# 1024-column projection jobs, one column half of the array for each 512, and half-panel pieces between the solve's levels

## Chip, cores and metric

One Trainium2 chip, 8 cores, one program on each. Core c computes the last 64 of 64·(c+1) tokens, so all cores do the same amount of work. The metric is device time in microseconds of the slowest core, as the median of several runs. There is no communication between cores.

Names used: PE is TensorE, "PEld" its weight loads, DVE is VectorE, ACT is ScalarE, POOL is GpSimd, SP is SyncE, which issues nearly all DMAs. PSUM has 8 banks of 128 partitions x 512 float32.

## The reference

One layer of a hybrid encoder, 512 tokens, width 1024, float32:

```
h    = RMSNorm(x)
proj = h @ w_in            -> q (1024) | k, v (128 each) | rwkv r, k, v (1024 each) | low-rank w, a (64 each), g (160) | gates (2 x 1024)
A    = sliding-window attention(q, k, v), 16 query heads, 2 key heads, window of 2 chunks of 64, sinks, relative bias
B    = RWKV-7 time mixing (state per head 64 x 64, delta rule), group norm, bonus, output gate
m    = sigmoid(gate_A) * (A @ w_branch[0]) + sigmoid(gate_B) * (B @ w_branch[1])
x    = x + RMSNorm(m @ w_out)
y    = x + RMSNorm(relu(RMSNorm(x) @ w_up)^2 @ w_down)      with w_up 1024 x 4096, w_down 4096 x 1024
```

## The kernel before

**Stages**, in the order of PE's program: 17 slabs of the k, v and low-rank projections over all 512 tokens, with split operands (up to some 147 us of the profile); keys, values and the first half of the query projection; scores of the RWKV chunks; second half of the query projection, low-rank gate (`GD_J`) and r projections (`R_J`); the triangular solve of four pairs of chunk blocks in 24 units; the output-gate matmuls; the state recurrence over 8 chunks; the second branch (`BB_J`), the output projection (`OUT_J`), and the feed-forward `UP_J` and `DOWN_J`.

**Jobs and panels.** From the query projection on, each projection is done for the core's own 64 tokens as a list of *jobs* of 512 output columns (`jobs`, 25 of them; the constants `Q_J` to `DOWN_J` are the first job of each kind). A job reads its weights in *panels*: `PK = 2` slabs of 128 rows x 512 columns up to the first branch (512 KB), `PKT = 4` slabs in the tail from `BB_J` on (1 MB). `panel_mm(n, q0, q1)` does the matmuls of panel n for the column quarters q0 to q1: the 64 tokens are the stationary operand (128 x 64), the weights stream. Even slabs add into partitions 0 to 63 of PSUM bank 6 or 7 (by the job's parity), odd slabs into partitions 64 to 127, so that neighbouring matmuls sit in different column halves of the array. A float32 matmul appears in the trace as two records; a PE transpose as one.

**After a job**, ACT copies the bank into `ytmp` (`evict(j)`, semaphore `job_ev`), and PE's `combine(j)` adds the two halves and turns the result round: four matmuls with `ytmp` as the stationary operand and `fold` (two stacked 64 x 64 identities) as the moving one, into half of bank 5 (or bank 1 for `LATE_HALF`), where feature columns stand on partitions. `FREE_BEFORE[j]` says how many times bank 5 must have been released (`cmb_free`). `run(...)` puts a job's combination behind the first panels of the next job.

**Panel buffers.** The first 44 panels go through a ring of 4 buffers: SP issues panel n once PE has finished panel n-4 (`panel_mm` semaphore). The tail's 40 panels of 1 MB use 18 buffers in memory that earlier stages release; from the 19th on, each waits for the panel that had its buffer.

**The units.** `units` lists (pair of chunk blocks, level k, stream s) with k = 0 to 5. For k < 5 `level(u)` runs 32 small matmuls (64 x 64 for k < 3, 64 x 32 and 32 x 32 for k = 3 and 4; 64 records); DVE (and ACT for k of 3 and 4) then updates the operands of the same stream's next level. For k = 5 there are two runs of 32 matmuls (`PS<-XX,RA`) and copies into `UL`. Between and inside these runs PE executes `piece(i)`: the panels of jobs `GA_J + 1` to `BA_J + 1` (second half of gate A, gate B, first branch), the first panel of a job whole, the other three in four quarters of 128 columns each. `n_parts` gives the pieces of a unit (2, or 4 for k of 4 and 5); they are 65 slots in all, of which the last 64 belong to the units and the first stands ahead of level 0. `GA_J` itself is done whole before that. `attention(u)` adds the attention's matmuls at chosen units. ACT mirrors the slots in `jobs_done`, where it evicts jobs and computes the gates' tanh from bank 5.

Of the kernel before, what the change touches and what calls it, by code (L numbers as in the profile page):

```python
# [24 lines left out]
P = 128  # L25
T = 512
# [38 lines left out]
FREE_BEFORE = [0, 0, 1, 2, 3, 4, 4, 5, 5, 6, 6, 7, 7, 8, 8, 9, 9, 10, 10, 11, 11, 12, 12, 13, 13]  # L65
# [4 lines left out]
def build(nc, xT, w_in, cols, sinks, onehot, rel_bias, wdec, waaa, wgate, w_br, w_out, w_up, w_down, out):  # L70
# [183 lines left out]
    for src, c0, n, kcs, lhs in (  # L254
            (win_s, Q0, 2, KC, lambda kc: hown[:, kc, CH:]), (win_s, GD0, 0, KC, lambda kc: hown[:, kc, CH - 1:]),
            (win_s, R0, 2, KC, lambda kc: hown[:, kc, CH - 1:]), (win_s, G0, 4, KC, lambda kc: hown[:, kc, CH:]),
            (wbr_s[0], 0, 2, KC, lambda kc: yA[:, kc, :]), (wbr_s[1], 0, 2, KC, lambda kc: yB[:, kc, :]),
            (wout_s, 0, 2, KC, lambda kc: gB[:, kc, :]), (wup_s, 0, 8, KC, lambda kc: hf[:, kc, :]),
            (wdn_s, 0, 2, KF, lambda kc: f[:, kc, :])):
# [38 lines left out]
    def _(sp):  # L298
# [5 lines left out]
        def panel(n):  # L304
# [19 lines left out]
            sp.dma_start(buf[:, :, 0:ncol], src[:, k:k + pk, c0:c0 + ncol]).then_inc(arrived, 16)  # L324
# [163 lines left out]
    def _(pe):  # L488
# [14 lines left out]
        def panel_mm(n, q0=0, q1=4):  # L503
# [124 lines left out]
        run(Q_J, last=False)  # L628
# [1006 lines left out]
```

## Time and profile before

| | |
|---|---|
| runs, median (lowest to highest) | 470.77 us (468.28 to 475.44), 3 runs |
| profiled execution, device time | 470.47 us |
| its span on the slowest core, core 3 | 468.7 us |
| spans of the eight cores | 456.6 to 468.7 us |
| busy: PE, DVE, ACT, POOL | 404.2, 240.6, 172.8, 47.5 us |
| mean granted clock of PE on core 3 | 0.920 |
| read from HBM | 78.22 MB |

Times of rows are microseconds from the first instruction of the span, on core 3. The granted clock is a share of 2.4 GHz; its two levels are 1.2 and 2.4 GHz, so a mean of 0.75 over a stretch stands for half of it at either. A matmul's end is modelled, so costs are best read from the start of one group to the start of the next.

### The profile page before, as it was taken

To read this page: it belongs to the slowest core of one execution; us is meant where nothing else is said; L and a number is where in the kernel's file an instruction comes from. 1 tells how busy PE (TensorE), PEld (TensorE's weight loads), DVE (VectorE), ACT (ScalarE), POOL (GpSimd) and SP (SyncE) were. 2 spreads that over 40 slices of the span, in tenths; PEclk is the share of its full clock that TensorE was granted. 3 is DMA by queue.
4 is the path that set the end of the run, shared out by engine and by line. 5 is a ranking of instruction groups with operands and counts; after the bars stand their busy time and mean duration, and the time that the engine had idled before them with its cause. 6 is when DMAs were issued, how large, how long until landed. Compare 5 with 4: busy or idle time off the path is not lost.

```text
span 468.7 us, 10030 instructions; the slowest of 8 cores (456.6 to 468.7 us)
## 1 busy us (share of the span) xinstructions
PE 404.2 (86%) x4342; PEld 263.4 (56%) x4342; DVE 240.6 (51%) x415; ACT 172.8 (37%) x340; POOL 47.5 (10%) x93
## 2 busy tenths in 40 slices
PE   0299899979999996997898989998877986999994
PEld 0066777656766663346567766786755542444332
DVE  2686776764883899994852461235633224000003
ACT  3636454563434231044284162247860111121001
POOL 8111010111110020141000000002120000000000
PEclk9999999979999997998999595979995895999998
DMA  7844749312301717675356252399993898999800
GB/s 201 197 82 99 172 84 274 89 46 48 89 0 26 202 23 209 208 218 181 118 152 186 73 157 54 118 318 333 306 357 98 251 295 305 300 339 308 306 0 22
DMA packets 61244, 80.21 MB, mean 171 GB/s; under 512 B 7632, under 2 KB 29552, under 8 KB 61200
## 3 DMA queue, kind: packets, MB, share of 16 engines
q1 hardware_dynamic: 58272, 77.31, 55.5%
q10 hardware_dynamic: 2928, 2.26, 2.7%
q8 instruction: 34, 0.56, 0.5%
q14 instruction: 10, 0.08, 0.1%
HBM read 78.22 MB, written 1.05 MB: 169 GB/s over the span
## 4 chain that ended last, share of the span: by engine, by line
PE 73%; DVE 10%; ACT 9%; issue 5%; DMA 3%; SPq 0%; DVEq 0%; ACTq 0%
PE PS L530 27%; PE PS L493 17%; PE PS L545 6%; PE PS L693 5%; PE PS L781 2%; ACT UV L1158 2%; PE PS L652 2%; ACT SV L1147 2%; DMA xs<-xT 2%; DMA ring<-w_in 1%; PE PS L868 1%; PE PS L869 1%; PE PS L600 1%; DVE XX L1449 1%; PE PS L852 1%
## 5 line engine op out<-in xcount | busy, mean ns | idle before, releaser
L493 PE MATMUL PS<-r1h,whi 128*128 128x512 f32 x136 | 56.9, 419 | 10.5 <-DVE r1l L1226 6.0
L493 PE MATMUL PS<-r1l,whi 128*128 128x512 f32 x136 | 55.4, 407 | 0.0
L493 PE MATMUL PS<-r1h,wlo 128*128 128x512 f32 x136 | 55.2, 406 | 0.0
L530 PE MATMUL PS<-ring,hown 128*64 128x128 f32 (+3 forms) x252 | 49.7, 428 | 4.7 <-DMA ring<-w_in 4.7
L912 ACT ACTIVATE ytmp<-PS 128x512 f32<-128x512 f32 (+2 forms) x25 | 14.6, 582 | 104.9 <-PE PS L530 96.5
L493 PEld LDWEIGHTS PS<-r1h,whi 128*128 128x128 f32 x136 | 26.9, 198 | 25.2 <-issue 18.8
L530 PE MATMUL PS<-panel,hf 128*64 128x512 f32 x128 | 31.4, 639 | 1.7 <-issue 1.7
L530 PEld LDWEIGHTS PS<-ring,hown 128*64 128x64 f32 (+1 forms) x252 | 18.1, 143 | 23.4 <-issue 19.7
L493 PEld LDWEIGHTS PS<-r1h,wlo 128*128 128x128 f32 x136 | 27.0, 198 | 6.1
L493 PEld LDWEIGHTS PS<-r1l,whi 128*128 128x128 f32 x136 | 27.1, 199 | 5.3
L545 PEld LDWEIGHTS PS<-fold,ytmp 128*128 128x128 f32 x176 | 22.7, 203 | 11.7 <-issue 9.7
L530 PE MATMUL PS<-panel,f 128*64 128x512 f32 x128 | 28.1, 595 | 0.0
L545 PE MATMUL PS<-fold,ytmp 128*128 128x64 f32 x176 | 25.4, 294 | 0.7 <-ACT ytmp L912 0.7
L1565 DVE TENSOR_TENSOR f<-rl 128x512 f32<-128x512 f32 x4 | 2.8, 692 | 41.2 <-ACT rl L1193 41.2
L1236 DVE TENSOR_TENSOR wlo<-raw,whi 128x1024 fp32r<-128x1024 f32 x17 | 20.8, 1223 | 0.6 <-ACT whi L905 0.6
L1529 DVE TENSOR_REDUCE ssq<-sqo 128x64 f32<-128x256 f32 x6 | 3.4, 589 | 34.0 <-ACT sqo L1200 25.7
L530 PEld LDWEIGHTS PS<-panel,hf 128*64 128x64 f32 x128 | 9.4, 146 | 18.1 <-issue 17.7
L905 ACT ACTIVATE whi<-raw 128x1024 fp32r<-128x1024 f32 x17 | 17.9, 1051 | 2.7 <-DMA raw<-w_in 2.7
L530 PEld LDWEIGHTS PS<-panel,f 128*64 128x64 f32 x128 | 8.9, 137 | 16.8 <-issue 16.6
L1479 DVE TENSOR_TENSOR SV<-PS,S 64x256 f32<-64x256 f32 x28 | 11.8, 421 | 12.7 <-PE PS L852 12.0
L955 ACT ACTIVATE t_kS<-PS,par 128x512 f32<-128x512 f32 x8 | 5.5, 690 | 34.2 <-PE PS L493 34.2
L1099 ACT ACTIVATE bk<-bk,wc 128x128 f32<-128x128 f32 x56 | 17.8, 389 | 0.7 <-issue 0.3
(236 smaller groups left out, 715.8 us busy)
## 6 DMA issues: line engine op xcount, KB each, us to landing
ring<-w_in SPq DMA_DIRECT2D x32, 512.0 KB, 5.8
panel<-w_up SPq DMA_DIRECT2D x16, 1024.0 KB, 15.3
panel<-w_down SPq DMA_DIRECT2D x16, 1024.0 KB, 15.2
raw<-w_in SPq DMA_DIRECT2D x17, 512.0 KB, 5.5
ring<-w_br SPq DMA_DIRECT2D x8, 512.0 KB, 3.7
panel<-w_br SPq DMA_DIRECT2D x4, 1024.0 KB, 8.6
panel<-w_out SPq DMA_DIRECT2D x4, 1024.0 KB, 16.7
xs<-xT SPq DMA_DIRECT2D x4, 512.0 KB, 8.2
```

The source lines that it names most:

```text
L493: r = mm(bank(bank_), w[:, n % 2, kc, :], x[:, kc, :], start=(kc == 0 and k == 0), stop=(kc == KC - 1 and k == 2))
L530: r = mm(acc[rows, cs], lhs(kc), buf[:, i, cs], start=(kc < step), stop=(kc >= kcs - step and q1 == 4))
L545: r = mm(bank(1 if j in LATE_HALF else 5)[0:m, c0:c0 + CH], ytmp[j % 2][0:k, i:i + m], rhs, start=True, stop=True)
L652: r = mm(ps[64 * o:64 * o + 64, c0:c0 + P], atl[64 * e:64 * e + 64, m, P * C + CH * o:P * C + CH * o + CH], bk[64 * e:64 * e + 64, m, 2 * ...
L693: r = mm(bank(2 * s + o)[c0:c0 + n, n * i:n * i + n], lhsT, rhs, start=True, stop=True)
L781: r = mm(bank(2 * i, 2)[cols_, CH * h:CH * h + CH], RA[2 * pair + i][rows, h, cols_], XT[rows, 2 * pair + i, h, :], start=True, stop=True)
L905: A(whi[:, n % 2], raw[:, n % 2], ACT.Copy).then_inc(S("w_hi"), 1)
L912: A(ytmp[j % 2][0:k, 0:ncol], bank(6 + j % 2)[0:k, 0:ncol], ACT.Copy).then_inc(S("job_ev"), 1)
L1099: A(bk[:, m, c, :], bk[:, m, c, :], ACT.Copy, scale=wc[:, m, c:c + 1]).then_inc(S("bk_sc"), 1)
L1147: A(SV[c % 2][64:128].rearrange("p (n two) j -> p n two j", two=2)[:, :, odd, :], v_bank(c)[64 * odd:64 * odd + 64].rearrange("p (n j) -> ...
L1236: TT(wlo[:, n % 2], raw[:, n % 2], whi[:, n % 2].bitcast(F32), SUB).then_inc(S("w_lo"), 1)
L1479: TT(SV[(c + 1) % 2][0:64, h:h + 4, :], group(g, hh), S2[0:64, g, 4 * hh:4 * hh + 4, :], A_) \
```

## The change

The query, both gate, first-branch and up projections become jobs of 1024 columns (`PAIRS`), 17 jobs in all. A panel of such a job holds half as many slabs, each 1024 columns wide, in the same bytes and the same buffers (`panel_view`). For each slab `panel_mm` runs two matmuls with the same 64 tokens: the first 512 columns into partitions 0 to 63, the second 512 into partitions 64 to 127. The two halves of the bank now hold different columns, complete, so `combine` has nothing to add: four PE transposes of 128 x 128, written to both halves of bank 5 at once, in place of twice four fold matmuls. One eviction replaces two.

Between the levels the pieces are halves of a panel (256 columns of each 512) instead of quarters. There are 35 slots: the three first ones, whole panels of gate A's second half, stand ahead of level 0; the other 32 belong to the units, one each, or two for k of 4 and 5. A piece comes after a level's last matmul (for k = 4 also in its middle, once in the stream s = 0), and after a run at k = 5. The query projection's first four panels run where its first job ran, the other four where the second did.

```
-Q_J, GD_J, R_J, GA_J, GB_J, BA_J, BB_J, OUT_J, UP_J, DOWN_J = 0, 2, 3, 5, 7, 9, 11, 13, 15, 23
-NJOB = 25
+Q_J, GD_J, R_J, GA_J, GB_J, BA_J, BB_J, OUT_J, UP_J, DOWN_J = 0, 1, 2, 4, 5, 6, 7, 9, 11, 15
+NJOB = 17
+PAIRS = (Q_J, GA_J, GB_J, BA_J, *range(UP_J, DOWN_J))
...
-    job_pk = [PK if j < BB_J else PKT for j in range(NJOB)]
+    job_pk = [(PK if j < BB_J else PKT) // (2 if j in PAIRS else 1) for j in range(NJOB)]
...
+    def panel_view(j, buf):
+        return buf[:].rearrange("p a b -> p (a b)").rearrange("p (k n) -> p k n", n=2 * T) if j in PAIRS else buf
...
-    n_parts = [4 if k >= 4 else 2 for _, k, _ in units]
-    job_slots = 1 + 4 * (KC // PK - 1)
-    n_slots = job_slots * (BB_J - GA_J - 1)
-    unit_slot = [n_slots - sum(n_parts[u:]) for u in range(len(units) + 1)]
+    n_parts = [2 if k >= 4 else 1 for _, k, _ in units]
+    GA_SPLIT = first_panel[GA_J] + KC // 2
+    slots, slot_range = [], {}
+    for j in (GA_J, GB_J, BA_J):
+        start = len(slots)
+        for n in range(max(GA_SPLIT, first_panel[j]), first_panel[j + 1]):
+            whole = n in (first_panel[j], GA_SPLIT, GA_SPLIT + 1, GA_SPLIT + 2)
+            slots += [(n, 0, 4)] if whole else [(n, 0, 2), (n, 2, 4)]
+        slot_range[j] = (start, len(slots))
+    unit_slot = [len(slots) - sum(n_parts[u:]) for u in range(len(units) + 1)]
...
             elif j == UP_J:
-                pe.wait_ge(S("hf"), p + 1)
+                pe.wait_ge(S("hf"), pk * p // 4 + 1)
...
+            if j in PAIRS:
+                for i in range(pk):
+                    kc = pk * p + i
+                    for half in range(2):
+                        r = mm(acc[64 * half:64 * half + 64, P * q0:P * q1], lhs(kc),
+                               panel_view(j, buf)[:, i, T * half + P * q0:T * half + P * q1], start=(kc == 0),
+                               stop=(kc == kcs - 1 and q1 == 4))
+                if q1 == 4:
+                    r.then_inc(S("panel_mm"), 1)
+                return
...
+            if j in PAIRS:
+                for i in range(4):
+                    r = tr(bank(5).rearrange("p (two i t) -> p two i t", two=2, i=4)[:, :, i, :],
+                           ytmp[j % 2][:, P * i:P * i + P], ident[:])
+                r.then_inc(S("comb_mm"), 1)
+                return
...
-                    if behind is not None and i == min(KC // job_pk[j], 4) - 1:
+                    if behind is not None and i == (1 if j >= BB_J else 3):
                         combine(behind)
...
-        run(Q_J, last=False)
+        for n in range(KC // 2):
+            panel_mm(n)
...
         def piece(i):
-            j, i = GA_J + 1 + i // job_slots, i % job_slots
-            n = first_panel[j]
-            if i == 0:
-                panel_mm(n)
-                return
-            if i == 1:
-                combine(j - 1)
-            panel_mm(n + 1 + (i - 1) // 4, (i - 1) % 4, (i - 1) % 4 + 1)
+            for j in (GB_J, BA_J):
+                if i == slot_range[j][0] + 1:
+                    combine(j - 1)
+            panel_mm(*slots[i])
...
-                if x % part == part - 1 and ((k, s) != (4, 1) or x in (7, 31)):
-                    for i in range(x // part if (k, s) != (4, 1) else x // 16, x // part + 1):
+                if x % part == part - 1 and ((k, s) != (4, 1) or x == 31):
+                    for i in range(x // part if (k, s) != (4, 1) else 0, x // part + 1):
                         piece(unit_slot[u] + i)
...
-        run(Q_J + 1, behind=Q_J)
+        for n in range(KC // 2, KC):
+            panel_mm(n)
+        combine(Q_J)
...
-        for n in range(ga + 1, ga + 4):
+        for n in range(ga + 1, GA_SPLIT):
...
-                        if x % 16 == 15 and (s, hh, x) != (1, 1, 15):
-                            for i in range(x // 16 if (s, hh) != (1, 1) else 0, x // 16 + 1):
-                                piece(unit_slot[u] + 2 * hh + i)
+                    piece(unit_slot[u] + hh)
...
-        pe.wait_ge(S("job_ev"), BA_J + 1)
+        pe.wait_ge(S("job_ev"), GB_J + 1)
...
-        combine(BA_J + 1)
+        combine(BA_J)
```

ACT's evictions, gates and waits follow the new job numbers; the second eviction of each of these jobs is gone.

## Rows read from the trace of the kernel before

**Rows 1.** The chain that ended last: its shares by engine.

```profile
PE 73%; DVE 10%; ACT 9%; issue 5%; DMA 3%; SPq 0%; DVEq 0%; ACTq 0%
```

**Rows 2.** Waits in 212 to 301 us, PE's and DVE's: total, times, longest us.

```profile
DVE UL L1430 <- PE PS L781: 15.8, 8, 3.4
...
PE PS L693 <- issue: 4.8, 3, 1.9
```

**Rows 3.** Timeline of PE, 244 to 253 us: start, duration, records as x.

```profile
244.45 1.08 PE L530 MATMUL PS<-ring,hown 128*64 128x512 f32 x4
245.46 0.69 PE L781 MATMUL PS<-XX,RA 64*64 64x64 f32 x32
246.08 1.10 PE L545 MATMUL PS<-fold,ytmp 128*128 128x64 f32 x8
247.12 0.44 PE L530 MATMUL PS<-ring,hown 128*64 128x128 f32 x4
247.48 0.69 PE L781 MATMUL PS<-XX,RA 64*64 64x64 f32 x32
...
251.40 1.16 PE L781 MATMUL PS<-XX,RA 64*64 64x64 f32 x64
252.49 0.66 PE L530 MATMUL PS<-ring,hown 128*64 128x128 f32 x8
```

**Rows 4.** Timeline of PE in the state recurrence: four transposes and what follows.

```profile
318.30 0.66 PE L818 MATMUL PS<-ident,bk 128*128 128x128 f32 x4
318.79 0.38 PE L823 MATMUL PS<-ident,vb 128*128 128x128 f32 x2
```

**Rows 5.** Timeline of DVE: first and last of a run without gaps.

```profile
224.19 1.78 DVE L1449 TENSOR_TENSOR XX<-PS,XX 64x256 f32<-64x256 f32 x4 [1.04 <-PE PS L693]
...
235.67 0.81 DVE L1440 COPY Q<-PS 32x256 f32<-32x256 f32 x2
```

**Rows 6.** Timeline of PE ahead of level 0; in brackets idle time and releaser.

```profile
184.40 9.19 PE L530 MATMUL PS<-ring,hown 128*65 128x512 f32 x16 [3.98 <-DMA ring<-w_in]
...
209.35 1.08 PE L530 MATMUL PS<-ring,hown 128*64 128x512 f32 x4 [0.36 <-DMA ring<-w_in]
212.02 0.69 PE L693 MATMUL PS<-XX,Asc 64*64 64x64 f32 x32 [1.59 <-ACT XX L1052]
```

**Rows 7.** SP's issues of line 324 in 206.5 to 210 us.

```profile
L324 SPq DMA_DIRECT2D ring<-w_in x3: 368/368/368, 207.3 to 209.0; - x3
...
DMA to landing us min/median/max: 5.4/5.9/6.4
```

**Rows 8.** DMA issues: count, KB each, median us to landing.

```profile
ring<-w_br SPq DMA_DIRECT2D x8, 512.0 KB, 3.7
...
wg<-wgate ACTq DMA_DIRECT2D x1, 512.0 KB, 3.6
```

**Rows 9.** Timeline of PE behind the output-gate matmuls.

```profile
307.79 1.97 PE L545 MATMUL PS<-fold,ytmp 128*128 128x64 f32 x8
309.55 1.06 PE L818 MATMUL PS<-ident,bk 128*128 128x128 f32 x4
310.41 0.64 PE L823 MATMUL PS<-ident,vb 128*128 128x128 f32 x2
```

**Rows 10.** The chain in order of time, feed-forward part: start, us.

```profile
402.54 3.58 PE PS L530 x16
406.13 1.04 PE PS L545 x8
...
449.80 10.47 PE PS L530 x48
```

**Rows 11.** Busy time by stretch; then granted clock, DMA share, GB/s.

```profile
253.00:279.00 26.00, 24.32 (x654) 18.00 (x650) 13.70 (x33) 9.58 (x33) 0.00 (x0) 0.80 0.37 106
279.00:301.00 22.00, 20.18 (x460) 14.14 (x458) 5.05 (x11) 7.11 (x18) 0.94 (x1) 0.69 0.32 98
```

**Rows 12.** The same view, late feed-forward.

```profile
440.00:446.00 6.00, 6.00 (x30) 2.01 (x28) 0.00 (x0) 0.60 (x1) 0.00 (x0) 1.00 0.63 238
```

More of the change, by code:

```diff
@@ L254, in build @@
     for src, c0, n, kcs, lhs in (
[L255 to L258, printed above, removed]
+            (win_s, Q0, 1, KC, lambda kc: hown[:, kc, CH:]), (win_s, GD0, 0, KC, lambda kc: hown[:, kc, CH - 1:]),
+            (win_s, R0, 2, KC, lambda kc: hown[:, kc, CH - 1:]), (win_s, G0, 2, KC, lambda kc: hown[:, kc, CH:]),
+            (wbr_s[0], 0, 1, KC, lambda kc: yA[:, kc, :]), (wbr_s[1], 0, 2, KC, lambda kc: yB[:, kc, :]),
+            (wout_s, 0, 2, KC, lambda kc: gB[:, kc, :]), (wup_s, 0, 4, KC, lambda kc: hf[:, kc, :]),
             (wdn_s, 0, 2, KF, lambda kc: f[:, kc, :])):
-        jobs += [(src, c0 + T * i, T if n else GDN, kcs, lhs) for i in range(max(n, 1))]
+        for i in range(max(n, 1)):
+            width = 2 * T if len(jobs) in PAIRS else T if n else GDN
+            jobs.append((src, c0 + width * i, width, kcs, lhs))
     assert len(jobs) == NJOB
-    job_pk = [PK if j < BB_J else PKT for j in range(NJOB)]
+    job_pk = [(PK if j < BB_J else PKT) // (2 if j in PAIRS else 1) for j in range(NJOB)]
     first_panel = [sum(jobs[i][3] // job_pk[i] for i in range(j)) for j in range(NJOB + 1)]
@@ L323, in panel @@
                 sp.wait_ge(S("panel_mm"), n - len(tail) + 1)
[L324 removed]
+            sp.dma_start(panel_view(j, buf)[:, :, 0:ncol], src[:, k:k + pk, c0:c0 + ncol]).then_inc(arrived, 16)
         sp.dma_start(par[:, 0:NCOL], cols).then_inc(S("par_in"), 16)
@@ L537, in combine @@
             after(pe, "cmb_free", FREE_BEFORE[j])
+            if j in PAIRS:
[4 more added lines that the diff above has]
+                return
             ncol = jobs[j][2]
             k = job_rows[j]
-            both = ((ident[0:k, 1:k], 0), (ident[0:k, 0:k - 1], 1)) if j in SHIFT_JOBS else ((fold[:], (j + 1) % 2 if j > GD_J else j % 2),)
+            both = ((ident[0:k, 1:k], 0), (ident[0:k, 0:k - 1], 1)) if j in SHIFT_JOBS else ((fold[:], (j + 1) % 2),)
             for rhs, half in both:
@@ L911, in evict @@
             after(act, "comb_mm", j - 1)
+            ncol = min(ncol, T)
             A(ytmp[j % 2][0:k, 0:ncol], bank(6 + j % 2)[0:k, 0:ncol], ACT.Copy).then_inc(S("job_ev"), 1)
@@ L1022, in _ @@
         A(bank(0, 2), XS0[:].rearrange("p q r c -> p (q r c)"), ACT.Copy).then_inc(S("xs_in"), 1)
-        evict(Q_J + 1)
-        act.wait_ge(S("comb_mm"), Q_J + 2)
+        evict(Q_J)
+        act.wait_ge(S("comb_mm"), Q_J + 1)
         A(q[:], v8(bank(5)), ACT.Copy).then_inc(S("q_ev"), 1)
@@ L1059, in gate @@
         def gate(dst, h_bias, j):
-            act.wait_ge(S("comb_mm"), j + 2)
+            act.wait_ge(S("comb_mm"), j + 1)
             for m in range(KC):
                 A(dst[:, m, :], v8(bank(5))[:, m, :], ACT.Tanh, scale=0.5, bias=col(h_bias, m)).then_inc(S("gate_t"), 1)
-        evict(GA_J)
         def attention(u):
@@ L1082, in jobs_done @@
         def jobs_done(i0, i1):
-            for j in range(GA_J + 1, BB_J):
-                start = job_slots * (j - GA_J - 1)
-                if j in (GB_J, BA_J) and i0 <= start + 1 < i1:
+            for j in (GA_J, GB_J, BA_J):
+                start, end = slot_range[j]
+                if j > GA_J and i0 <= start + 1 < i1:
                     gate(*((gA, H_GB0, GA_J) if j == GB_J else (gB, H_GB1, GB_J)))
@@ L1090, in jobs_done @@
                     act.sem_inc(S("cmb_free"), 1)
-                if i0 < start + job_slots <= i1:
+                if i0 < end <= i1:
                     evict(j)
@@ L1188, in _ @@
         for u in range(4):
-            evict(UP_J + 2 * u)
-            evict(UP_J + 2 * u + 1)
-            act.wait_ge(S("comb_mm"), UP_J + 2 * u + 2)
+            evict(UP_J + u)
+            act.wait_ge(S("comb_mm"), UP_J + u + 1)
             after(act, "f", u - 1)
@@ L1453, in _ @@
         TT(bvb[:], bvb[:], wide("ln_b"), A_).then_inc(S("bvb"), 1)
-        dve.wait_ge(S("comb_mm"), BA_J + 2)
+        dve.wait_ge(S("comb_mm"), BA_J + 1)
         dve.wait_ge(S("gate_t"), KC)
```

6 lines of the change are left out of this document (2 added, 4 removed).

## The prediction, made before the change was run

> **What bounds the kernel now.** I read the chain of work that ended last, then the waits by engine, then, for the stretch that the change touches most, the timelines of TensorE (PE), VectorE (DVE), ScalarE (ACT) and the queue of SyncE. Nearly three quarters of the chain is PE's [rows 1], so work taken from PE counts unless something else is late at that place. Three stretches matter. The first is the 24 units of the triangular solve (six levels k for two pairs of chunks, two streams s each), which run from 212 to 301 us. Between the units PE runs the gate and branch projections in pieces. Which engine is late there? DVE idles for PE, in one group alone for 15.8 us, and PE's own largest wait there is 4.8 us put down to "issue", that is, to nothing that the trace shows [rows 2]. So PE sets the pace of the stage as a whole. The second is the feed-forward up projection, 392 to 430 us, where PE works without a gap. The third is what lies between the units and the state recurrence: the output-gate matmuls and one last combination.
>
> **Prices.** All of one core at the full clock, start of one group to start of the next [rows 3]: a quarter piece (two 128-column matmuls, four records) 0.36 us; a whole panel of two 512-column matmuls 1.01; a fold combination of one 512-column job 1.04; half a level, 32 records, 0.62, so 1.24 for a level cut in two; a run of 64 records in one go 1.09. Every cut in a run thus costs 0.15. Four PE transposes of 128 columns, which is what the new combination of a 1024-column job consists of, take 0.49 in the state stage [rows 4], where four fold matmuls would take 1.04.
>
> A **half piece** (two 256-column matmuls) does not occur. It costs no less than a quarter piece (0.36, if loading the weights sets its pace) and no more than two of them (0.72). On the line between 128 columns (0.36) and 512 (1.01) it is 0.58, and I take that.
>
> **Part 1: pieces in the units.** Before, the 24 units hold 60 quarter pieces, 4 whole panels and 5 folds: 21.6 + 4.0 + 5.2 = 30.8 us. After, they hold 30 half pieces, 2 whole panels and 2 transposing combinations: 17.4 + 2.0 + 1.0 = 20.4. That takes off 10.4. Pieces now stand behind a level and no longer in its middle: 16 units of k < 4 and 6 of the 8 runs at k = 5 lose a cut, 22 x 0.15 = 3.3. Together PE loses 13.7 us of work here.
>
> Not all of it can be cashed. Units 0 to 7 hold 15 quarters, a whole panel and two folds (8.5) and will hold 7 halves, a whole panel and a transposing combination (5.6); with 8 cuts at 0.15 that is 4.1 of the 13.7. But there the softmax shares DVE with the level updates: from 224.19 to the copies at 235.67 DVE works back to back and the next level waits for those copies [rows 5]. So PE's 4.1 buys only an earlier start of that DVE run. I count it against the loss of part 2. In units 12 to 17 the update of a unit takes DVE 1.78 us [rows 5], 3.56 for two, against 2 x (1.09 + 0.58) = 3.34 on PE: DVE becomes the pace by about 0.2 per level, 0.6 for three. Units 8 to 23 then give 13.7 - 4.1 - 0.6 = **9.0**. Bounds: 2.6, if only the folds go there (three of 1.04 against one of 0.49) and waits take the rest; 13.7, if units 0 to 7 pay too.
>
> **Part 2: more before the first level.** To make room, seven whole gate panels now precede level 0, where five did. The fifth ended its start row at 209.35, after a wait for its DMA, and level 0 began at 212.02, after a wait of 1.59 for ACT's last copy of the transposed solve [rows 6]. On SyncE's queue the next three panels wait for their ring slot, are issued from 207.3 to 209.0 and take 5.4 to 6.4 us to land [rows 7]: the sixth lands near 212.7 and the seventh near 214.1. A panel takes 1.01, so level 0 starts near 215.1, **3.1 later**. Queued behind that wait on PE are level 0, the combination of the gate job and the first attention scores; DVE waits for them. Bounds: 0, where the wait for the copies is already longer (those of other cores differ), to 3.1. Against it stand the 4.1 of units 0 to 7, partly lost to DVE. I take the net of units 0 to 7 and this delay as 0, with -1 to +3.1.
>
> Those panels arrive in 4 KB runs where they came in 2 KB ones. In the trace 512 KB took 3.7 us to land in 2 KB runs (branch weights) and 3.6 in 4 KB runs (low-rank gate weights) [rows 8], so the sum gives longer runs nothing. The Trainium skill (Perfetto Trace Analysis, DMA Optimizations) holds that going from 2 KB to 4 KB can improve throughput a great deal. By that rule the delay of part 2 could vanish and the sum would end 3 us lower; the trace does not agree so far.
>
> **Part 3: after the units.** The output-gate matmuls are unchanged; their wait is now for an eviction that is long done. The combination behind them ran at the lower clock, 1.76 us for a fold, and the transposes behind it took 0.86 [rows 9]: **0.9** off.
>
> **Part 4: the up projection.** A 512-column job is 3.58 us of matmuls and 1.04 of fold [rows 10]. A 1024-column job has the same matmuls twice (two per 128 rows, alternating between the column halves of the array as now), so 7.16, and one transposing combination. Eight folds become four: 8 x 1.04 - 4 x 0.49 = **6.4** off. Bounds: 4.1, if a transposing combination costs as much as a fold, to 6.4. Is anything late next? The combination stands two panels behind its job, 3.6 us, and hides the eviction and its wait; without that cover it would add about 0.7 a job. The DMA queue must still deliver: the last down panel lands in the window 440 to 446, the last in which DMA engines move anything, for 0.63 of it [rows 12], so near 444, while PE starts that panel at 449.80 + 5/6 x 10.47 = 458.5 [rows 10]. The 14 us of slack shrink to about 8, since the issue of the down panels follows the start of the up projection. No loss.
>
> **Edits with no effect.** The query projection keeps its matmuls; its combination now waits for the one eviction (it used to run behind another fold), and its two folds of 1.04 become 0.49 plus that wait. Either way PE then waits 3.98 for a panel of the next job [rows 6], which hides it; with that cover gone it would be worth under 1 us. ACT loses eight evictions off the path. The tail panels, their number, slots and waits are the same.
>
> **Sum.** 0 + 9.0 + 0.9 + 6.4 = 16.3 off. The profiled execution took 470.5 us, 468.7 of span and 1.8 around it, and lies at the median of the runs (470.8). So 470.5 - 16.3 = **454**.
>
> **Rivals.** *The handovers set the pace of the units.* If a level waits for DVE's and ACT's copies wherever PE gets shorter, PE idles for what it saves: only 0.9 + 6.4 remain, 463; with the full delay of part 2, 466. For it: the DVE run of units 2 to 6. Against it: DVE's idle time behind PE in the other units [rows 2].
>
> *A clock that stays up.* In 279 to 301 the mean granted clock was 0.69 [rows 11], that is, some 2 x 0.31 x 22 = 13.6 us at 1.2 GHz instead of 2.4, where a fold cost 1.76 against 1.04, 1.7 times. If the shorter stretch avoids this, 0.41 x 13.6 = 5.6 comes on top: 448.
>
> *A clock that falls, which ends slower than before.* PE gets emptier in the units, and waits for two DMAs ahead of level 0. From 253 to 301 the clock was low already for some 24 us: 13.6 as above, and 2 x 0.20 x 26 = 10.4 in 253 to 279 [rows 11]. Mechanism: PE idles behind DVE, the granted clock drops to 1.2 GHz for the units, PE is the bound again at 1.7 times the price. Each microsecond at the lower level costs 0.41, so 40 us more of it cancel the 16.3. If the other 65 of the stage's 89 us were low too, 65 x 0.41 = 27 would bring the time to 481.
>
> *The change doesn't do what it says.* Both halves of a pair now load the same rows of the input. If they ran one after the other instead of side by side, the up projection would take 28.6 us more, 483. Nothing speaks for it: today's two halves stream different panel rows at the same rate.
>
> **How the numbers follow.** Forecast (448 to 461) 0.60; handovers 0.18; clock stays up 0.10; clock falls 0.09; no overlap 0.03. The range reaches from 444 (clock stays up, with units 0 to 7 paying 4.1) to 466 (handovers with the full delay), and leaves out the two slow cases and little else. A change of 2% is about what a measurement of this kernel can tell: below 461.1 is faster, above 479.9 slower. Faster: 0.56 of the forecast, 0.10 and 0.05 of the handover case, 0.71. Slower: the last two in part, 0.07. The rest, 0.22, is within.
>
> **What would show it.** Half pieces at 0.5 to 0.65 us; 64 records of a level in one group; level 0 behind a wait for a ring panel of 1 to 3 us; the stretch from level 0 to the last combination some 10 us shorter; combinations of the up projection near 0.5 us; the up stage at 31 to 32 us instead of 38. Wrong would be: half pieces near 0.72, a transposing combination near 1 us, DVE never idle in units 8 to 23, or a clock at the lower level for over half of the units.

## The result, and the profile after

The changed kernel took 458.89 us at the median (457.31 to 460.04, 4 runs), the kernel before beside it 472.69: a ratio of 0.973, 95% interval 0.968 to 0.977. The forecast was 454, with a range of 444 to 466. In a second comparison, on another chip, the ratio was 0.967 (0.956 to 0.978). In some executions one die runs at a lower clock and takes a few per cent longer; ratios leave these out, and for e1 to e4 below, where they left one run of the kernel before and none of e3, no ratio is given and stages are read instead.

The slowest core is another in each execution, so stages are compared as means over the eight cores, in us. "Units" is the stretch from the first matmul of level 0 to the first output-gate matmul, "lead" the one from the first low-rank-gate matmul to level 0, "up" the up projection. "No releaser" is PE's idle time that the waits put down to issue; "low" is time at the lower of the two clock levels, from the granted clock of the stretch; "end" is the end of PE's last matmul.

| | lead | units | PE busy | PE idle | of it no releaser | low | up | end |
|---|---|---|---|---|---|---|---|---|
| before | 33.9 | 83.8 | 78.5 | 5.4 | 3.3 | 19.1 | 38.1 | 457.7 |
| changed | 35.7 | 73.7 | 63.4 | 10.3 | 7.4 | 14.6 | 33.7 | 444.0 |
| changed, again (e10) | 35.8 | 73.1 | 63.9 | 9.2 | 6.1 | 16.7 | 32.2 | 441.1 |

(PE busy, PE idle, no releaser and low are those of the units.) Two gains are plain, 10 us in the units and 4.4 to 5.9 in the up projection, and two losses: the lead is 1.8 longer, and PE idles 4 to 5 us more in the units.

The page of the changed kernel, its chain of waits by engine (beside [rows 1]; there PE had 73%, issue 5%):

```profile
PE 64%; DVE 20%; ACT 7%; issue 6%; DMA 2%; SPq 0%; DVEq 0%; ACTq 0%
```

This is core 0, [rows 1] is core 3. By the mean of the eight cores the shares moved less: PE 69 to 66, DVE 16 to 15, issue 4.7 to 5.7.

Core 2 had the same mean clock in the units of both kernels. Busy time in that stretch of the kernel before: length, then busy time (with instructions) of PE, PE's weight loads, DVE, ACT, GpSimd; then granted clock, DMA share, GB/s:

```profile
210.66:293.81 83.15, 77.84 (x2227) 58.20 (x2227) 41.65 (x90) 34.82 (x101) 0.94 (x1) 0.90 0.41 124
```

and of the changed kernel:

```profile
213.71:288.27 74.56, 63.83 (x2068) 43.69 (x2066) 41.49 (x90) 33.78 (x98) 0.95 (x1) 0.90 0.43 131
```

PE lost 14.0 us of busy time and 159 records; the stretch lost 8.6, so 5.4 went into waiting. On what? PE's waits in 205 to 290 us of the changed kernel, same core (total, times, longest; beside [rows 2]):

```profile
PE PS L719 <- issue: 4.4, 4, 2.0
PE PS L809 <- issue: 3.0, 2, 1.5
PE PS L542 <- DMA ring<-w_in: 2.2, 1, 2.2
PE PS L719 <- DVE XX L1471: 2.2, 3, 1.2
PE PS L719 <- DVE Q L1462: 0.8, 1, 0.8
```

The kernel before on that core (205 to 295 us):

```profile
PE PS L693 <- DVE XX L1373: 3.8, 1, 3.8
PE PS L693 <- issue: 2.4, 2, 1.7
PE PS L693 <- DVE XX L1449: 1.7, 2, 0.9
PE PS L781 <- issue: 0.6, 1, 0.6
PE PS L781 <- DVE XX L1440: 0.2, 1, 0.2
```

Two of these rows lie ahead of level 0, in the lead: the wait of 3.8 for DVE's L1373 and the DMA wait of 2.2. Within the units "issue" grew from 3.0 to 7.4, and the waits for DVE from 1.9 to 3.0. By the mean of the cores it is 3.3 to 7.4 and 1.8 to 2.6 (6.1 and 2.7 in e10).

Nearly all of the waits for DVE lie in units 0 to 9, which end with the first matmul of k = 5. There the chain that ended last shows who set the pace. Core 2, units 0 to 9, the kernel before (210.66 to 240.74), then the changed kernel (213.71 to 242.07):

```profile
by line: PE PS L693 27.5%; PE PS L530 24.5%; DVE XX L1449 16.3%; PE PS L721 9.1%; PE PS L545 7.5%; DVE asm L1391 4.1%; DVE lg L1397 4.1%; PE PS L729 3.9%; issue 1.9%; PE PS L781 0.8%; DVE asm L1393 0.6%; DVE asm L1395 0.6%
```

```profile
by line: DVE XX L1471 22.8%; PE PS L542 15.5%; PE PS L719 13.1%; DVE Q L1468 10.8%; issue 8.4%; PE PS L757 7.4%; DVE lg L1409 4.9%; DVE asm L1413 4.3%; DVE asm L1422 4.3%; DVE lg L1419 4.3%; DVE Q L1462 2.5%; DVE bias L1403 1.8%; DVE asm L1
```

As the mean of the cores DVE has 7.7 of the 30.6 us of these units before, and 15.4 of 28.4 after: it is the pace of over half of them now. Behind unit 9 its part is 0.4 us at most, and there PE's waits are those put down to issue.

The prices of [rows 3] and the wait of [rows 6], in the timeline of PE, changed kernel, core 0:

```profile
209.36 1.08 PE L542 MATMUL PS<-ring,hown 128*64 128x512 f32 x4 [1.89 <-DMA ring<-w_in]
210.60 1.08 PE L542 MATMUL PS<-ring,hown 128*64 128x512 f32 x4 [0.16 <-DMA ring<-w_in]
211.83 1.16 PE L719 MATMUL PS<-XX,Asc 64*64 64x64 f32 x64
212.92 0.65 PE L542 MATMUL PS<-ring,hown 128*64 128x256 f32 x4
213.50 0.98 PE L749 MATMUL PS<-kd,q 64*64 64x128 f32 x14
```

A level is one run of 64 records and takes 1.09 from start to start; a half piece takes 0.58. The sixth and seventh panel come late, and level 0 stands behind them.

Where PE waits for "issue", in the units of pair 1, same core:

```profile
268.36 0.59 PE L719 MATMUL PS<-XX,Asc 64*32 64x32 f32 x45 [0.72 <-issue]
268.88 0.65 PE L542 MATMUL PS<-ring,yA 128*64 128x256 f32 x4
269.46 0.76 PE L719 MATMUL PS<-XX,Asc 64*32 64x32 f32 x64
270.15 0.65 PE L542 MATMUL PS<-ring,yA 128*64 128x256 f32 x4
270.73 0.31 PE L719 MATMUL PS<-Q,XX 32*32 32x32 f32 x11
272.75 0.38 PE L719 MATMUL PS<-Q,XX 32*32 32x32 f32 x21 [1.71 <-issue]
```

The stops fall in the middle of a run of like matmuls, so no semaphore asks for them. Count what lies between the two: 45 + 4 + 64 + 4 + 11 = 128 records, that is matmul instructions, each with its weight load. All through the stage the count from stop to stop lies within a few of 128 or of a multiple of it. The table of DMA queues has a queue that no line of the kernel issues on; changed kernel, whole span (packets, MB, share):

```profile
q8 instruction: 33, 0.54, 0.5%
```

33 packets of 16 KB. The start and duration of these packets on core 0 stand beside PE's stops as follows:

| packet starts | landed | PE goes on | idle before |
|---|---|---|---|
| 256.54 | 257.56 | 258.86 | 0.28 |
| 260.78 | 261.89 | 263.23 | 0.34 |
| 266.10 | 267.06 | 268.36 | 0.72 |
| 270.33 | 271.22 | 272.75 | 1.71 |
| 274.96 | 275.84 | 277.28 | 0.65 |
| 285.03 | 286.77 | 288.16 | 2.03 |

Each stop ends 1.3 to 1.5 us after a packet has landed. So it is in all of them: 66 stops on the eight cores of the changed kernel, and 27 in the kernel before. The number of these packets also follows PE's instructions: 33 on every core here, 35 in e7 below, where PE has 512 instructions more, which is two packets at 256 each, and 32 with the whole panels of e6. PE was waiting for its own instructions. The Trainium skill (Runtime: NRT & Kernel Launch, Instruction fetch mechanics) says that an engine's instructions arrive in 16 KiB blocks of 256 by a DMA queue of its own, and that crossing a block's end is mostly hidden. The first half agrees with the 16 KB packets and with 128 matmul instructions and as many weight loads between stops; of the second the measurement says otherwise in this stage, 7.4 us per core of 74.

Behind the output-gate matmuls (beside [rows 9]), changed kernel, core 0: the last output-gate matmuls, the combination, the first transposes of the recurrence.

```profile
299.08 0.69 PE L827 MATMUL PS<-sg,wg 32*128 32x64 f32 x2
299.70 1.11 PE L563 MATMUL PS<-ident,ytmp 128*128 128x128 f32 x4
300.60 1.06 PE L844 MATMUL PS<-ident,bk 128*128 128x128 f32 x4
```

The up projection (beside [rows 10]), same core:

```profile
398.26 0.66 PE L563 MATMUL PS<-ident,ytmp 128*128 128x128 f32 x4
398.85 7.09 PE L542 MATMUL PS<-panel,hf 128*64 128x512 f32 x32
405.87 0.66 PE L563 MATMUL PS<-ident,ytmp 128*128 128x128 f32 x4
406.45 7.09 PE L542 MATMUL PS<-panel,hf 128*64 128x512 f32 x32
```

A transposing combination takes 0.59 (398.26 to 398.85), a job's matmuls 7.02. On core 7 a full job ran from 389.22 to 397.78, 8.56, at a granted clock of 0.81. That is no mean of the two levels named ahead: the record has 0.81 on this core all through 388.5 to 398.8 us.

```profile
389.00:398.00 9.00, 9.00 (x37) 2.72 (x36) 0.69 (x1) 1.20 (x2) 0.00 (x0) 0.81 0.97 308
```

### The profile page after: what moved, and what is told of

The parts are those of the page before. It is cut to its first block, busy times and chain, and to the rows that moved or that the text cites. A ratio compares the mean times of both kernels' runs of the same rounds, so it can differ in the third digit from the quotient of the medians.

```text
span 455.6 us, 9569 instructions; the slowest of 8 cores (439.2 to 455.6 us)
## 1 busy us (share of the span) xinstructions
PE 389.1 (85%) x4126; PEld 245.0 (54%) x4126; DVE 240.5 (53%) x415; ACT 168.2 (37%) x332; POOL 48.7 (11%) x93
## 4 chain that ended last, share of the span: by engine, by line
PE 64%; DVE 20%; ACT 7%; issue 6%; DMA 2%; SPq 0%; DVEq 0%; ACTq 0%
PE PS L506 18%; PE PS L542 12%; PE PS L553 10%; PE PS L719 4%; DVE Tt L1353 3%; ACT UV L1181 2%; PE PS L809 2%; DMA xs<-xT 2%; ACT SV L1170 2%; DVE PS L1381 2%; DVE stmp L1378 2%; DVE XX L1471 1%; PE PS L844 1%; PE PS L682 1%; PE PS L574 1%
## 5 line engine op out<-in xcount | busy, mean ns | idle before, releaser
L506 PE MATMUL PS<-r1h,whi 128*128 128x512 f32 x136 | 57.1, 420 | 10.0 <-DVE r1l L1248 5.5
L939 ACT ACTIVATE ytmp<-PS 128x512 f32<-128x512 f32 (+2 forms) x17 | 9.8, 579 | 92.4 <-PE PS L553 62.1
L542 PE MATMUL PS<-ring,hown 128*64 128x256 f32 (+1 forms) x128 | 28.5, 552 | 2.1 <-DMA ring<-w_in 2.0
L1258 DVE TENSOR_TENSOR wlo<-raw,whi 128x1024 fp32r<-128x1024 f32 x17 | 20.7, 1217 | 0.8 <-ACT whi L931 0.8
L553 PE MATMUL PS<-ring,hown 128*65 128x512 f32 (+1 forms) x48 | 18.5, 538 | 2.0 <-DMA ring<-w_in 2.0
L1501 DVE TENSOR_TENSOR SV<-PS,S 64x256 f32<-64x256 f32 x28 | 11.8, 421 | 12.8 <-PE PS L878 12.2
L982 ACT ACTIVATE t_kS<-PS,par 128x512 f32<-128x512 f32 x8 | 5.5, 689 | 34.4 <-PE PS L506 34.4
L1353 DVE STREAM_TRANSPOSE Tt<-Asc 32x1024 f32<-32x1024 f32 x8 | 17.0, 2123 | 0.2
L1452 DVE COPY UL<-PS 128x512 f32<-128x512 f32 x8 | 5.5, 692 | 19.0 <-PE PS L809 19.0
```

The source lines that it names most:

```text
L506: r = mm(bank(bank_), w[:, n % 2, kc, :], x[:, kc, :], start=(kc == 0 and k == 0), stop=(kc == KC - 1 and k == 2))
L542: r = mm(acc[64 * half:64 * half + 64, P * q0:P * q1], lhs(kc), panel_view(j, buf)[:, i, T * half + P * q0:T * half + P * q1], start=(kc = ...
L553: r = mm(acc[rows, cs], lhs(kc), buf[:, i, cs], start=(kc < step), stop=(kc >= kcs - step and q1 == 4))
L939: A(ytmp[j % 2][0:k, 0:ncol], bank(6 + j % 2)[0:k, 0:ncol], ACT.Copy).then_inc(S("job_ev"), 1)
L1258: TT(wlo[:, n % 2], raw[:, n % 2], whi[:, n % 2].bitcast(F32), SUB).then_inc(S("w_lo"), 1)
L1353: nc.vector.transpose(Tt[rows].rearrange("p q e -> p (q e)")[:, 1056 * hh:1056 * hh + 1024] .rearrange("p (r s) -> p s r", r=32), Asc[rows ...
```

## The experiments

Theories at the start. One: PE's work shrinks as priced, and what is missing in the units are handovers to DVE and ACT. Two: the faster levels ask for instructions faster than they come. In the up projection: does the change itself bring the clock of 0.81, or not?

**e1: the kernel before with 1024-column jobs in the up projection alone.**

```
+PAIRS = tuple(range(UP_J, DOWN_J))
...
-            (wout_s, 0, 2, KC, lambda kc: gB[:, kc, :]), (wup_s, 0, 8, KC, lambda kc: hf[:, kc, :]),
+            (wout_s, 0, 2, KC, lambda kc: gB[:, kc, :]), (wup_s, 0, 4, KC, lambda kc: hf[:, kc, :]),
...
```

> Only the up projection gets 1024-column jobs; the units keep 512-column jobs and quarter pieces. If the two parts of the change add up, this one gives what the up and down stages lost between the two traces: 38.1 to 33.7 us from the first up to the first down matmul, and 0.4 more behind it, as the mean of the eight cores, so some 4.9 us, a ratio near 0.990. The forecast had 6.4 here (ratio 0.986). Two theories of the missing 1.5: (a) a transposing combination costs 0.59 instead of 0.49, four times, and the rest is a granted clock of 0.81 that the undivided 7 us runs of matmuls bring on some cores: then the clock of 0.81 appears in this kernel's up stage too; (b) the clock of 0.81 came from something else in the changed kernel (the cores arriving at the up stage at other times): then the up stage runs at 1.00 here, takes about 32.5 us, and the gain is 5.5 or more.

Measured: 460.2 to 463.3 us, against 471.7 before; up stage 32.3 (before 38.1), units 83.3. The granted clock was 1.00 from 398 to 410 us on all cores. So the pairs alone brought 5.8 here, without the 0.81 of the changed kernel's first profile. The changed kernel itself, profiled again in e10, had 1.00 there on all cores and 32.2.

That does not clear the 1024-column jobs. In the up stage 0.81 stands on 44 of the 80 cores of the ten profiles with such jobs: on some or all cores of the first profile and of e3 and e5 to e9, where the stage took 33.7 to 35.6, and on none in e1, e10 and e11 (32.2 to 32.4). In the three profiles with 512-column up jobs (before, e2, e4) it stands on none of 24. Core 0 of e6, then of e1, from 398 to 410 us, with 50 and 58 records in the same 12 us:

```profile
398.00:410.00 12.00, 12.00 (x50) 4.00 (x48) 0.79 (x2) 1.79 (x3) 0.00 (x0) 0.81 1.02 330
```

```profile
398.00:410.00 12.00, 12.00 (x58) 4.12 (x55) 0.69 (x1) 1.79 (x3) 0.00 (x0) 1.00 0.95 286
```

So theory (a), that the undivided runs bring this clock on some cores, stands open. Four of the seven profiles with it (e5 to e8) come from one chip, in a comparison that profiled no kernel with 512-column up jobs, so the chip is not ruled out either.

**e2: the changed kernel with eight 512-column jobs in the up projection.**

```
-PAIRS = (Q_J, GA_J, GB_J, BA_J, *range(UP_J, DOWN_J))
+PAIRS = (Q_J, GA_J, GB_J, BA_J)
...
```

> Only query, gates and first branch get 1024-column jobs, with half pieces; the up projection is as before. If the parts add up: level 0 to the output-gate matmuls 73.7 us as in the changed kernel (83.8 before, means of the cores), 1.8 lost ahead of level 0, so 8.3 to 9 us off, a ratio of 0.981; the up stage at 38 us with a granted clock of 1.00 behind its warm-up. If the units' gain hung together with the up stage (the clock), this and the other part would not add up to 13.8.

Measured: 461.2 to 465.6 us; lead 37.2, units 73.5, up 38.2. (Two cores had 0.81 for most of the lead and the units; the other six give 36.2 and 73.6.) e1 and e2 add up: 83.8 - 83.3 and 83.8 - 73.5 in the units, 5.8 and -0.1 in the up stage.

**e3: the changed kernel with quarter pieces at their old places, five whole panels ahead of level 0.**

```
-    n_parts = [2 if k >= 4 else 1 for _, k, _ in units]
+    n_parts = [4 if k >= 4 else 2 for _, k, _ in units]
...
-            slots += [(n, 0, 4)] if whole else [(n, 0, 2), (n, 2, 4)]
+            slots += [(n, 0, 4)] if whole else [(n, q, q + 1) for q in range(4)]
...
```

> The changed kernel with the old quarter pieces at their old places, in the middle of levels too, and five whole panels ahead of level 0 as before. Theory of the forecast (PE's work is the pace, so size and place of the pieces matter): PE has 60 quarters, 4 whole panels and 2 transposing combinations in the units, 26.8 us against 20.4 with half pieces, and 3.3 more for cut runs; of these some 6 us come back: level 0 to the output gate 78 to 80 us, and 1 to 2 saved ahead of it, time 463 to 465 where the changed kernel has 459, a ratio to before of 0.983. Rival (the handovers to DVE and ACT or PE's issue set the pace, the pieces only fill): within 1.5 us of the changed kernel, ratio 0.973 to 0.976.

**e4: the kernel before with half pieces behind the levels, no 1024-column jobs.**

```
-    n_parts = [4 if k >= 4 else 2 for _, k, _ in units]
+    n_parts = [2 if k >= 4 else 1 for _, k, _ in units]
...
-            panel_mm(n + 1 + (i - 1) // 4, (i - 1) % 4, (i - 1) % 4 + 1)
+            panel_mm(n + 1 + (i - 1) // 2, 2 * ((i - 1) % 2), 2 * ((i - 1) % 2) + 2)
...
```

> The kernel before with half pieces behind the levels instead of quarters, and nothing else: jobs of 512 columns, fold combinations, up projection as before. By PE's work: 28 half pieces, 4 whole panels and 4 folds are 24.4 us instead of 30.8, and 3.3 less for cut runs, 9.7 in all; with the same share lost as in the changed kernel (10.1 of 13.7 came through) some 7 us, level 0 to output gate 77, a ratio of 0.985. If the pairing of columns is what counts and not the pieces: under 3 us, ratio 0.994 or more. If PE's stalls put down to issue grow as PE gets faster here too (3.3 us before, 7.4 in the changed kernel, means of the cores), their cause is the pace of the units and not the 1024-column jobs.

Measured, e3 and e4 (457.7 to 465.7 us for e3; 469.77 for e4, 465.8 to 472.2):

| | lead | units | PE busy | PE idle | of it no releaser | low |
|---|---|---|---|---|---|---|
| e3, wide jobs in quarters | 34.4 | 76.6 | 71.2 | 5.4 | 3.9 | 11.3 |
| e4, halves of narrow jobs | 36.8 | 74.2 | 64.8 | 9.4 | 7.0 | 8.3 |

The units fall by 7.2 and 9.6, together more than the 10.1 of both. The clock explains that: a microsecond at the lower level costs 0.41 (the prediction's figure, from [rows 3] and [rows 9]). With 0.41 x low taken off, PE's work is 70.6 before, 66.5 in e3, 61.4 in e4 and 57.4 in the changed kernel: 4.1 from the wide jobs and 9.2 from the halves, together the 13.2 of both. Taken off the length of the units, it leaves 4.0 less for the wide jobs and 5.1 for the halves, 9.1 together, against 8.2 and 9.7 for both in the two profiles: the work of the wide jobs was paid in full, that of the halves in little over half. And the waits without a releaser come with the halves, not with the wide jobs: 3.9 in e3 (1.6 to 5.5 by core) and 7.0 in e4 (5.2 to 8.1), against 3.3 before. One core of each with the same clock, e3, core 1:

```profile
209.98:286.14 76.16, 71.65 (x2194) 51.49 (x2194) 41.66 (x90) 35.54 (x105) 1.67 (x2) 0.91 0.46 144
```

e4, core 5:

```profile
216.30:290.62 74.32, 66.70 (x2093) 46.43 (x2091) 41.64 (x90) 33.27 (x95) 0.94 (x1) 0.91 0.44 133
```

PE's busy time is 5.0 less in the second, the stretch 1.8.

**e5: the changed kernel with five whole panels ahead of level 0 instead of seven.**

```
-    n_parts = [2 if k >= 4 else 1 for _, k, _ in units]
+    n_parts = [2 if k >= 3 else 1 for _, k, _ in units]
...
-            whole = n in (first_panel[j], GA_SPLIT, GA_SPLIT + 1, GA_SPLIT + 2)
+            whole = n in (first_panel[j], GA_SPLIT)
```

> The changed kernel with five whole panels ahead of level 0 instead of seven; the two panels become four half pieces more in the units of k = 3. The cores' mean from the first low-rank-gate matmul to level 0 was 33.9 us before, 35.7 with seven panels, 34.4 with five in the kernel with quarter pieces. If the two panels cost what they wait for (DMA waits of 2.0 us per core there): back to 34 here, level 0 to output gate 1.5 to 3 us longer for 4 half pieces more (4 x 0.58 = 2.3 of PE's work), in sum within 1 us of the changed kernel. If PE's work in the units were free (handovers as pace): 1.5 us faster in sum.

Measured: 458.86 us, ratio 0.970 (0.959 to 0.981), that is, the changed kernel's. Lead 34.4, so 1.3 of the 1.8 came from the two panels; units 74.7, 1.0 more, although they were at the lower clock for some 7 us less. What starts earlier ends no earlier.

**e6: whole panels between the units.** One cut less in a panel, and 60 records less.

```
-    n_parts = [2 if k >= 4 else 1 for _, k, _ in units]
+    n_parts = [1 if k >= 4 or s == 1 or (pair, k) == (1, 0) else 0 for pair, k, s in units]
...
-            slots += [(n, 0, 4)] if whole else [(n, 0, 2), (n, 2, 4)]
+            slots += [(n, 0, 4)]
...
```

> The changed kernel with whole panels as pieces, one in every other unit for k < 4 and one in each for k of 4 and 5; three whole panels ahead as in the changed kernel. PE's work: 17 whole panels and 2 combinations, 18.2 us, against 20.4; 60 records fewer in the units. If PE's work and its issue stalls set the pace, 2 to 4 us less from level 0 to output gate than the changed kernel's 73.7 (means of the cores), a ratio to the kernel before of 0.967. If the pieces are needed behind each level to fill the wait for DVE (they also keep PE busy there), the levels without a piece wait for DVE, and it is the same or up to 3 us longer.

Measured: 456.62 us, ratio 0.967 (0.960 to 0.975); it is taken up again with e11.

**e7: 256 short records more.** The first half of each level k < 4 of the second pair is issued twice, with the same operands and place.

```
-                r = mm(bank(2 * s + o)[c0:c0 + n, n * i:n * i + n], lhsT, rhs, start=True, stop=True)
+                for _ in range(2 if pair == 1 and k < 4 and x < 16 else 1):
+                    r = mm(bank(2 * s + o)[c0:c0 + n, n * i:n * i + n], lhsT, rhs, start=True, stop=True)
```

> The changed kernel with the first 16 matmuls of each level of k < 4 of the second pair (units 12 to 19) issued twice: 256 records more, and as many weight loads, with the same results. At 1.09 us for 64 records this is 4.4 us of PE's work. Theory: PE's stalls put down to issue come every 128 records (256 instructions with the weight loads) because instructions reach PE no faster than about 4.4 us per 128 records; then 256 more cost 2 x 4.4 = 8.8 us where stalls already stand, 6 to 9 in all, and the stalls become more. Rival A, PE's work is the pace: 4.4. Rival B, handovers to DVE are the pace: under 2.

**e8: a few long matmuls more.** The bonus matmul (128x512) is repeated in five units, its result not used.

```
+            if BON_AT < u < BON_AT + 6:
+                pe.wait_ge(S("bvb"), 1)
+                mm(bank(4), bdones[:], flat(kpo), start=True, stop=True)
```

> The changed kernel with about the same work added to PE in few instructions: the 512-column bonus matmul (two records, 1.05 us) once more in each of units 17 to 21, 5.2 us in 10 records, with the same result in a bank that nobody reads then. Theory of the instruction supply: the stalls (7.4 us per core in the units) shrink by most of it, since instructions arrive while PE is at the long matmuls; net 0 to 2.5 us. Rival A, PE's work is the pace: 5 us. Rival B, handovers: under 2 as well, but then the stalls stay and DVE's wait for PE does not grow.

Measured, e7 and e8, against the mean of the changed kernel's two profiles:

| | time | ratio | units | PE work, clock taken off | PE idle | of it no releaser | low |
|---|---|---|---|---|---|---|---|
| changed (mean of two) | | | 73.4 | 57.3 | 9.8 | 6.8 | 15.7 |
| e7, short | 466.41 | 0.984 (0.975 to 0.992) | 79.8 | 62.6 | 12.6 | 9.8 | 11.3 |
| e8, long | 459.75 | 0.970 (0.959 to 0.981) | 74.5 | 62.1 | 8.2 | 5.3 | 10.3 |

Nearly the same work on PE, 5.3 and 4.8 us; the units grew by 6.4 and by 1.1. The short matmuls, two blocks of instructions, added 3 us of waiting on top; the long ones, ten records, ran in part where PE would have waited, and took 1.5 away. Both kernels were at the lower clock for 4 to 5 us less, worth 1.8 and 2.2, so "long matmuls are nearly free here" is half the clock's doing. But the waits without a releaser moved in opposite directions, while those for DVE in the units stayed (2.4 and 2.6, against 2.6): the supply of instructions explains that, handovers don't. In e8 they were to shrink by most of their 7.4 and shrank by 1.5, little more than the 1.3 between the changed kernel's two profiles, so e7 is the stronger half of this. e7, core 2, then e8, core 7:

```profile
207.39:289.77 82.38, 70.07 (x2322) 49.80 (x2322) 41.65 (x90) 33.87 (x98) 0.94 (x1) 0.88 0.38 115
```

```profile
206.73:283.64 76.91, 67.80 (x2077) 43.79 (x2077) 41.67 (x90) 33.77 (x98) 0.94 (x1) 0.91 0.41 128
```

Length less busy time of PE: 12.3 and 9.1.

**e10, e11, e9: the changed kernel and whole panels again, and whole panels with five ahead.** e10 and e11 have no edit of their own; e9 against e11:

```
-    n_parts = [1 if k >= 4 or s == 1 or (pair, k) == (1, 0) else 0 for pair, k, s in units]
+    n_parts = [1 if k >= 4 or s == 1 or pair == 1 and k < 3 else 0 for pair, k, s in units]
```

> The changed kernel once more, beside the two whole-panel kernels and the kernel before on one chip, as the base for both. Ratio to the kernel before 0.965 to 0.980, as measured the first time (0.973). Instruction blocks theory (PE's stalls without a releaser are waits for the next block of 256 instructions): 6 to 9 us of such stalls per core between 205 and 305 us again, and each of them ends 1.2 to 1.8 us after a 16 KB packet of PE's instruction queue has landed. Rival (the stalls come from semaphores that the profile does not place): some stalls have no such packet just ahead of them.

> The kernel with whole panels between the units once more, against the changed kernel on the same chip. Fifteen times two half pieces (2 x 0.58) become one whole panel (1.01), 2.3 us less work on PE, with 60 records fewer of some 2,250. PE work theory: 2 to 2.5 us faster than the changed kernel (ratio between them 0.995). Instruction blocks theory: the level runs draw the same blocks at the same pace, so 0 to 1 us, and stalls without a releaser stay at 7 to 9 us per core.

> Whole panels between the units and five of them ahead of the first level, as in the kernel before, not seven: two panels of 1.01 us go from ahead of level 0 into the units of the second pair of chunks. Level 0 starts 1 to 2 us earlier by the mean of the cores (35.7 us behind the low-rank gate matmuls with seven ahead, 34.4 with five). Instruction blocks theory: two panels are 8 records of long matmuls, which PE runs while it would wait for a block, so the units grow by 0 to 1 and the whole is 1 to 2 us faster than with seven ahead. PE work theory: the units grow by 2.0 and the whole stays within 0.5 us, or is slower.

Measured, side by side on one chip, with e6 from another beside them:

| | ratio to before | lead | units | PE work, clock taken off | PE idle | of it no releaser | low |
|---|---|---|---|---|---|---|---|
| e10, changed | 0.967 (0.956 to 0.978) | 35.8 | 73.1 | 57.1 | 9.2 | 6.1 | 16.7 |
| e6, first time | 0.967 (0.960 to 0.975) | 36.2 | 70.4 | 54.5 | 13.0 | 7.9 | 7.1 |
| e11, whole panels | 0.950 (0.940 to 0.961) | 36.2 | 70.2 | 54.3 | 12.3 | 7.2 | 8.7 |
| e9, with five ahead | 0.962 (0.954 to 0.970) | 34.4 | 71.8 | 56.2 | 11.0 | 5.8 | 11.2 |

All 50, 52 and 39 stops without a releaser in e10, e11 and e9 ended 0.9 to 1.6 us after a packet had landed.

e11 has the lowest ratio, but its interval overlaps that of the changed kernel beside it, it rests on two of seven runs (449.6 and 444.9), and the same kernel had 0.967 in e6: that whole panels are faster is not shown. The units are 3.1 shorter by the mean of both profiles, more than either theory said. PE has 2.9 less work, and all of it went into waiting: 0.8 more without a releaser, 1.2 for DVE, 1.1 for ACT, so that handovers took more of it than blocks did. What is left, 3.2, is the clock: 7.9 us at the lower level instead of 15.7. Both pairs of profiles show that, but why the granted clock held up no run shows. One core of e11 (core 2), for the row of the changed kernel above:

```profile
207.40:276.25 68.85, 58.56 (x2006) 38.96 (x2006) 41.02 (x89) 33.91 (x98) 0.95 (x1) 0.93 0.44 137
```

In e9 level 0 came 1.8 earlier and the units grew by 1.6, so that the two together gained 0.2, as the work theory said. But the parts are those of the blocks theory: PE's work grew by 1.9, its waits shrank by 1.3 (those without a releaser from 7.2 to 5.8; in the units DVE's went from 4.0 to 3.7, ACT's from 1.0 to 1.5), and 2.5 us more at the lower clock cost 1.0. At the same clock the units would have grown by 0.6, within that theory's 0 to 1. PE's waits of e9, core 2, from 205 us on:

```profile
PE PS L718 <- DVE XX L1395: 6.2, 1, 6.2
PE PS L718 <- issue: 3.3, 3, 1.9
PE PS L718 <- DVE XX L1471: 2.8, 2, 2.2
```

The wait of 6.2 for DVE, where e11 had 1.9 for the same line on this core, lies ahead of level 0: with two panels fewer in front, PE stands there sooner and waits longer.

## Why the prediction came out as it did, step by step

**Prices.** The half piece was put at 0.58 on the line between two rows and is 0.58. The unbroken level at 1.09 held too. The transposing combination was taken at 0.49, from transposes that follow one another in the recurrence [rows 4]; behind and ahead of panel matmuls it takes 0.59.

**Part 1, units.** The work removed was 13.7 by the sum and 13.2 by the busy time with the clock taken off; e3 and e4 give 4.1 and 9.2 apart. What could not be cashed was 4.7 by the sum, all of it for DVE (4.1 in units 0 to 7, 0.6 in units 12 to 17), and 4.9 by the idle time. That agreement hides a failed step. The two halves of the stage, means of the cores (work with 0.41 x low taken off):

| | length | work | idle | waits for DVE | no releaser | low |
|---|---|---|---|---|---|---|
| units 0 to 9, before | 30.6 | 25.6 | 2.1 | 1.7 | 0.3 | 7.1 |
| changed | 28.4 | 20.7 | 3.9 | 2.6 | 1.2 | 9.2 |
| changed, again | 28.5 | 20.5 | 4.0 | 2.7 | 1.2 | 9.6 |
| units 10 to 23, before | 53.3 | 45.0 | 3.3 | 0.1 | 3.0 | 12.1 |
| changed | 45.3 | 36.8 | 6.3 | 0.0 | 6.2 | 5.2 |
| changed, again | 44.6 | 36.5 | 5.2 | 0.0 | 5.0 | 7.1 |

In units 0 to 9 the mechanism was right: DVE's run became the pace, and 4.9 us of work shortened them by 2.2 (the first eight were to give nothing). In units 10 to 23 the step failed: the wait of 0.6 for DVE did not come, and the waits without a releaser, which had no term in the sum, took 3.2 (2.0 in the second profile) of the 8.2 us of work. That 8.0 (8.7) came through there, where units 8 to 23 were to give 9.0, is luck: the time at the lower clock fell by 6.9 us (5.0), worth 2.8 (2.0), nearly what those waits took. Why it fell, no run shows. The prediction saw 4.8 us of "issue" [rows 2] and read it as time that the trace doesn't explain, with no price. It was the row that mattered. A level and a half piece are 68 records in 1.67 us, so 128 in 3.1; before, a level in two parts with two quarters was 72 in 1.96, 128 in 3.5. Where blocks follow each other within 5 us, they came 4.1 us apart at the median, in either kernel.

**Part 2, level 0 later.** Forecast up to 3.1, measured 1.8 (-0.2 to 3.9 by core), of which e5 gives 1.3 to the two panels. The net of this and the units, -8.3 and -8.8 in the two profiles, stands against -9.0. The rule of the Trainium skill weighed there (Perfetto Trace Analysis, DMA Optimizations) is not decided: the 512 KB input panels, 24 of 32 now in 4 KB runs, landed in 5.2 us on core 3 against 5.8 (by core from 1.3 less to 0.3 more), the branch panels, all in 4 KB runs, in 3.7 as in [rows 8]; and the delay did not vanish.

**Part 3.** The combination takes 0.90 at the lower clock, as said, where a fold took 1.76. The stretch from the first output-gate matmul to the recurrence hardly moved, 8.9 to 8.8 (8.4 in e10), for the output-gate matmuls were at the lower clock for 6.1 us instead of 5.1. So 0.1 to 0.5, not 0.9.

**Part 4, up projection.** Forecast 6.4. With a combination of 0.59 it would have been 8 x 1.04 - 4 x 0.59 = 6.0; measured 5.9 in e10 and 5.8 in e1. The 4.4 of the first profile goes with a mean granted clock of 0.86 to 0.93 from 398 to 410 us on six of the eight cores. The sum had no term for that, and it is no single case: seven of the ten profiles with 1024-column up jobs have 0.81 there (see e1), and their stage is 2.5 to 4.4 shorter than before instead of 5.7 to 5.9. Nothing was late next: PE ran without a gap.

**Sum.** By the mean of the cores the two profiles end 13.7 and 16.6 us earlier, where 16.3 was forecast. The four parts make 12.8 and 15.2 of it; the rest lies in stretches that the sum left at nothing, above all ahead of the first low-rank-gate matmul (0.5 and 1.1) and in the down projection (0.4 and 0.5). Of the rivals, "the handovers set the pace" had the right shape, a wait in the place of the work taken away; in units 10 to 23 it was the wrong wait. The clock stayed up a little in the units (19.1 us low became 14.6 and 16.7), worth 1 to 2 us; it did not fall there, as a rival feared, but in the up projection in the first profile. The halves of a pair do overlap: the 32 records of a 1024-column job take 7.02.

## What to carry to other kernels

Before pricing "issue" at nothing, count the matmul records between two such stops and look at the instruction queue in the table of DMA queues: if the count is the same each time, the engine waits for its instructions. Where many small matmuls run back to back, work taken off PE is paid only down to the pace at which blocks arrive. Here 256 short records more made the stage 6.4 us longer for 5.3 us of work, ten long ones 1.1 for 4.8, with some 2 us given back by the clock in either. Sum up waits for the stretch in question alone: from 205 us on PE's waits for DVE fell from 3.9 to 2.7, in the units, without what lies ahead of level 0, they grew from 1.8 to 2.6. And price an operation from a row with the same neighbours: four transposes cost 0.49 among transposes and 0.59 among matmuls.

## What was not expected of the hardware

In the 13 profiles of this study all 670 of PE's stops without a releaser between 205 and 305 us ended 0.9 to 1.8 us after a 16 KB packet of the instruction queue had landed, 1.4 at the median. The packets took 0.9 to 2.7 us each, 1.0 at the median, and on no core did one start less than 3.2 us after the one before. Why a packet isn't asked for earlier, no run here shows.
